# Start of a streaming-encoder kernel: x in two loads, a halved first weight chunk, the memory tokens later, matmuls of the identity first

## The edit

The load of x becomes two loads of 512 columns, each with a semaphore of its own. TensorE runs eight matmuls of the identity by itself into bank 7 before it waits for x, and transposes each half of x when that half is there. The first chunk of weights becomes two chunks of 256 rows, so that the first block has three chunks (256, 256 and 512 rows). ScalarE and VectorE split x tiles 0 and 1, then chunk 0, then x tiles 2 and 3, then chunks 1 and 2. The memory tokens are loaded after three chunks in place of one, and transposed after the second chunk, which is the same place in the product as before.

```diff
--- before.py
+++ after.py
@@ -62,6 +62,8 @@
     def add_block(name, w, col, cols, ck=CK):
         rows = w.shape[0] // P
         sizes = [min(ck, rows - k) for k in range(0, rows, ck)]
+        if not chunks:
+            sizes = [CK // 2, CK // 2, CK]
         blocks[name] = (len(chunks), sizes, cols)
         k = 0
         for n in sizes:
@@ -443,12 +445,19 @@
                 m.then_inc(filled[5], 1)
 
             pe.wait_ge(sem("ident_made"), 1)
-            pe.wait_ge(sem("x_in"), 16)
-            transposes("0x", X, KT, 0)
+
+            for _ in range(8):
+                nc.tensor.matmul(bank[7][:, 0:P], ident[:, :], ident[:, :], start=True, stop=True,
+                                 skip_group_check=True)
+            for half in range(2):
+                pe.wait_ge(sem(f"x_in{half}"), 16)
+                transposes(f"0x{half}", X[:, :, half * W:(half + 1) * W], KT // 2, 2 * half)
+                for q in range(2):
+                    fillings[f"0x.{2 * half + q}"] = fillings[f"0x{half}.{q}"]
 
             def mem_transposes(c):
 
-                if c == 0:
+                if c == 1:
                     pe.wait_ge(sem("mem_in"), 16)
                     transposes("m", mem_tok, KT, 4)
 
@@ -820,9 +829,12 @@
 
         @block.sync
         def _(sp):
-            sp.dma_start(X[:, :, :], x[0].rearrange("(t p) d -> p t d", p=P)).then_inc(sem("x_in"), 16)
+            for half in range(2):
+                col = slice(half * W, (half + 1) * W)
+                sp.dma_start(X[:, :, col], x[0][:, col].rearrange("(t p) d -> p t d", p=P))\
+                  .then_inc(sem(f"x_in{half}"), 16)
             for c, (src, n, cols) in enumerate(chunks):
-                if c == 1:
+                if c == NSPL:
                     sp.dma_start(mem_tok[:, :, :], mem[0].rearrange("(t p) d -> p t d", p=P))\
                       .then_inc(sem("mem_in"), 16)
                 if c >= NRAW:
@@ -1050,9 +1062,9 @@
                 unused[0] += 1
                 nc.scalar.activation(warm[:, c:c + 1], ones[:, 0:1], func)
 
-            def split_to(key, hi):
-
-                for q in range(4):
+            def split_to(key, hi, tiles=range(4)):
+
+                for q in tiles:
                     b = wait_filled(act, f"{key}.{q}")
                     copy(hi[:, 2 * q:2 * q + 2, :].rearrange("p k t -> p (k t)"), b[:, :])\
                         .then_inc(sem("t_hi"), 1)
@@ -1080,7 +1092,9 @@
                 empties(copy(MV[:, 0, (blk - 2) * W:(blk - 1) * W], bank_of(f"{name}.0")[:, :]),
                         f"{name}.0")
 
-            split_to("0x", xT_hi)
+            split_to("0x", xT_hi, (0, 1))
+            split(0)
+            split_to("0x", xT_hi, (2, 3))
             split(NSPL - 1)
             split_to("m", mT_hi)
             for l in range(2):
@@ -1385,8 +1399,8 @@
                 dve.wait_ge(sem("t_hi"), t_hi[0])
                 empties(tt(dst, b[:, :], hi.bitcast(F32), ALU.subtract), key)
 
-            def split_to(key, hi, lo):
-                for q in range(4):
+            def split_to(key, hi, lo, tiles=range(4)):
+                for q in tiles:
                     flat = "p k t -> p (k t)"
                     rest(lo[:, 2 * q:2 * q + 2, :].rearrange(flat), bank_of(f"{key}.{q}"),
                          hi[:, 2 * q:2 * q + 2, :].rearrange(flat), f"{key}.{q}")
@@ -1454,7 +1468,9 @@
                 empties(copy(MV[:, 1, (blk - 2) * W:(blk - 1) * W], bank_of(f"{name}.1")[:, :]),
                         f"{name}.1")
 
-            split_to("0x", xT_hi, xT_lo)
+            split_to("0x", xT_hi, xT_lo, (0, 1))
+            split(0)
+            split_to("0x", xT_hi, xT_lo, (2, 3))
             split(NSPL - 1)
             split_to("m", mT_hi, mT_lo)
             dve.wait_ge(sem("masks0"), 1)
```

## The computation

```python
for i in range(DEPTH):                       # DEPTH = 2, 256 frames, D_MODEL = 1024
    mix = even_mixer(h, ...) if i == 0 else odd_mixer(h, ...)      # h @ w_in, attention, @ w_out
    h = layer_norm(ALPHA * h + mix, ...)
    h = layer_norm(ALPHA * h + memory_attention(h, mem, ...), ...)
    ffn = swiglu(h, ...) if i == 0 else moe_swiglu(h, ...)         # top 2 of 8 experts
    h = layer_norm(ALPHA * h + ffn, ...)
```

## The kernel as it stood

| | before |
|---|---|
| median of 3 runs | 1689.61 us (1689.59 to 1690.06) |
| the profiled execution: its own time | 1691.19 us |
| the profiled execution: its span in the trace | 1689.4 us |
| TensorE (PE) busy | 1626.8 us, 96% of the span |
| VectorE (DVE) busy | 1263.6 us, 75% |
| ScalarE (ACT) busy | 1035.0 us, 61% |
| mean DMA rate | 284 GB/s |
| mean granted TensorE clock | 0.985 of full speed |

### Profiler output for the unedited kernel

How to read it: one execution, slowest core, us unless ns; L and a number is a source line. 1 busy time by engine, 2 the same in 40 slices (tenths; PEclk the granted TensorE clock), 3 DMA queues, 4 the chain that set the end, 5 groups by cost and what they waited for, 6 DMA issues and landing times.

```text
span 1689.4 us, 21502 instructions
## 1 busy us (share of the span) xinstructions
PE 1626.8 (96%) x7698; PEld 1344.8 (80%) x7698; DVE 1263.6 (75%) x1107; ACT 1035.0 (61%) x926; POOL 103.6 (6%) x121
## 2 busy tenths in 40 slices
PE   7999989999999998899999999999999999999996
PEld 6787768888787787688888888888888888888775
DVE  5576555555655574698898888889889888988996
ACT  4463535443435544377777777777777777777663
POOL 1002010000112210100000000000000000000110
PEclk9999999999999999899999999999999999999999
DMA  9525816556466453499999999999999999999992
GB/s 325 175 100 181 292 52 205 167 164 221 164 191 202 132 177 98 149 365 358 386 388 359 390 388 358 389 383 372 389 363 382 389 367 383 388 362 384 366 362 103
DMA packets 237815, 480.11 MB, mean 284 GB/s; under 512 B 8192, under 2 KB 11296, under 8 KB 237760
## 3 DMA queue, kind: packets, MB, share of 16 engines
q1 hardware_dynamic: 229456, 454.06, 75.2%
q0 software_dynamic: 6288, 21.63, 4.0%
q10 hardware_dynamic: 2016, 3.67, 0.6%
HBM read 473.54 MB, written 11.03 MB: 287 GB/s over the span
## 4 chain that ended last, share of the span: by engine, by line
PE 83%; DVE 7%; issue 6%; ACT 2%; DMA 1%; POOL 1%; DVEq 0%; ACTq 0%; POOLq 0%
PE bank L376 25%; PE bank L378 25%; PE bank L377 25%; PE bank L420 2%; PE bank L800 1%; DVE w_lo L1866 1%; DMA c_add<-gate_rows 1%; PE bank L652 1%; DVE w_lo L1380 1%; DVE X L1417 1%; DVE X L1426 1%; ACT w_hi L1030 1%; POOL c_add L878 1%; DVE stats L1406 0%; PE bank L631 0%
## 5 line engine op out<-in xcount | busy, mean ns | idle before, releaser
L1030 ACT ACTIVATE w_hi<-raw 128x2048 fp32r<-128x2048 f32 x321 | 608.7, 1901 | 262.8 <-PE bank L378 253.2
L1866 DVE TENSOR_TENSOR w_lo<-raw,w_hi 128x2048 fp32r<-128x2048 f32 x221 | 503.1, 2290 | 82.3 <-ACT w_hi L1030 78.5
L1380 DVE TENSOR_TENSOR w_lo<-raw,w_hi 128x2048 fp32r<-128x2048 f32 (+1 forms) x95 | 211.0, 2225 | 160.3 <-ACT w_hi L1030 159.7
L376 PE MATMUL bank<-w_hi,xe_hi 128*128 128x512 f32 x736 | 293.0, 398 | 1.5 <-DVE w_lo L1866 1.5
L378 PE MATMUL bank<-w_hi,xe_lo 128*128 128x512 f32 x736 | 288.0, 391 | 0.0
L377 PE MATMUL bank<-w_lo,xe_hi 128*128 128x512 f32 x736 | 287.3, 390 | 0.0
L376 PE MATMUL bank<-w_hi,xT_hi 128*128 128x512 f32 (+1 forms) x560 | 216.6, 387 | 8.3 <-DVE w_lo L1380 5.4
L377 PE MATMUL bank<-w_lo,xT_hi 128*128 128x512 f32 (+1 forms) x560 | 214.2, 383 | 0.0
L378 PE MATMUL bank<-w_hi,xT_lo 128*128 128x512 f32 (+1 forms) x560 | 214.1, 382 | 0.0
L378 PEld LDWEIGHTS bank<-w_hi,xe_lo 128*128 128x128 f32 x736 | 138.5, 188 | 29.9
L376 PEld LDWEIGHTS bank<-w_hi,xe_hi 128*128 128x128 f32 x736 | 138.6, 188 | 29.1 <-DVE w_lo L1866 1.9
(11 more groups left out here) (282 smaller groups left out, 2183.9 us busy)
## 6 DMA issues: line engine op xcount, KB each, us to landing
raw<-in_moe_w_gate_dram SPq DMA_DIRECT2D x96, 1024.0 KB, 8.8
raw<-in_moe_w_up_dram SPq DMA_DIRECT2D x96, 1024.0 KB, 8.3
raw<-in_moe_w_down_dram SPq DMA_DIRECT2D x96, 1024.0 KB, 7.3
raw<-in_mem_wkv_dram SPq DMA_DIRECT2D x16, 1024.0 KB, 5.0
raw_more<-in_moe_w_up_dram SPq DMA_DIRECT2D x16, 1024.0 KB, 8.6
raw_more<-in_moe_w_gate_dram SPq DMA_DIRECT2D x16, 1024.0 KB, 8.7
raw_more<-in_moe_w_down_dram SPq DMA_DIRECT2D x16, 1024.0 KB, 7.7
raw<-in_c_w_in_dram SPq DMA_DIRECT2D x12, 1024.0 KB, 5.1
```

What stands on the lines that cost most here:

```text
L376: nc.tensor.matmul(d, xh, hi[:, k, :], start=(first and k == 0), stop=False)
L1030: return nc.scalar.activation(dst, src, ACT.Copy)
L1380: tt(w_lo[s][:, 0:n], raw[c % NRAW][:, 0:n], w_hi[s][:, 0:n].bitcast(F32), ALU.subtract).then_inc(lo_made, 1)
L1866: tt(w_lo[s][:, :], raw_exp[r][:, :], w_hi[s][:, :].bitcast(F32), ALU.subtract).then_inc(lo_made, 1)
```

## Forecast, written ahead of the run

The prediction took the first 30 us to be bound by a serial chain, not TensorE's work. It summed 5 (earlier start) + 1 (clock) - 1 (second block's wait) = 5 us, forecasting 1684.7 us, range 1682.4 to 1687.3.

## On the chip

New time over old: 0.9983, so close to no change.

| | before | changed |
|---|---|---|
| median, run in turn on one chip | 1691.46 us (14 runs, 1689.59 to 1696.69) | 1688.65 us (14 runs, 1686.47 to 1691.64) |
| ratio, 95% interval | | 0.9983 (0.9976 to 0.9991) |
| span of the profiled execution | 1689.4 us | 1685.8 us |
| first weight chunk lands (1 MB before, half of it changed) | 10.4 us | 8.91 us |
| first matmul of the first block | 14.99 us | 11.51 us |

The kernel is faster by 0.17%, between 1.5 and 4.1 us by the interval. The landings are the issue time of the first `raw` load plus its time to landing. All starts and landings come from one profiled execution of each kernel.

A forecast was written before the change was run, and what follows sets the result against it.

The forecast's parts named there:

- the first product at about 10 us: Start of the first block: the first product was to start at about 10 us, 5 us earlier than 15.0.
- A start that comes earlier moves the end by as much: Whole kernel: later TensorE is 96% busy and nearly every wait hangs on it, so the end should move equally.
- two copies of x (1.0): Serial chain before the first product: two of ScalarE's four copies of x tiles go away, 1.0 us.
- half a weight copy (1.0): Serial chain before the first product: half of ScalarE's copy of the first weight chunk goes away, 1.0 us.
- half a subtraction (1.15): Serial chain before the first product: half of VectorE's subtraction for the first weight chunk goes away, 1.15 us.
- half of x's load (1.4): Serial chain's start: the second half MB of x, at 364 GB/s, no longer has to be awaited, 1.4 us.
- the 364 GB/s of a later stretch: DMA rate the prediction took for this stage, giving 1.4 us for the second half MB of x.
- x transposed until 8.39 us: Serial chain before the change: x lands at 5.85 us and is transposed until 8.39, then ScalarE copies.
- The matmuls of the identity lift the clock: 1 us counted: First matmuls, at half the clock: up to 2 us gained if the clock is lifted, nothing if it falls; 1 counted.
- The second block waits for its split, 1 us: Second block, pulled forward to about 25 us: ScalarE copies memory tiles (2.1 us) first, so its chunk is some 1 us late.

## Afterwards

### Why the prediction was right in direction and wrong in size

The main cause of the gain: the first product of the layer needs a smaller chunk of weights (512 KB in place of 1 MB), and the new order of the splits no longer puts all of x ahead of it. The first product starts at 11.51 us in place of 14.99, and the second block of weights at 26.48 in place of 30.01. Halving the chunk alone brought the start to 12.90 us; the new order, with the matmuls of the identity and the later memory tokens, to 12.10; the halves of x to 11.51.

The main cause of the shortfall: the prediction put the first product at about 10 us, and the first chunk landed too late for that, at 8.91 us. The DMA rate fell from some 390 to between 46 and 140 GB/s for 1.5 us because of three tiny loads that GpSimd issues at the start (`sinks`, 32 bytes to each of 128 partitions, and two parameters of a gate in pieces of 64 bytes). With the two gate loads moved away the dip stayed. With all three moved away the chunk landed at 7.4 us, the first product started at 10.26 and the second block at 25.16, 4.85 us earlier than before.

- **A start that comes earlier moves the end by as much.** Not shown. The one pair of traces agrees, 3.5 us at the first product and 3.6 at the end, but by luck. Between them the lead went down and up. These rows, of layer 0's down projection and of the experts' first products (minimum, median and maximum ns, then first and last start in us), are first of the kernel before and then of the changed one:

```profile
L376 PE MATMUL bank<-w_hi,hT_hi x88: 389/389/476, 378.9 to 438.6; 128*128 128x512 f32 x88
L376 PE MATMUL bank<-w_hi,xe_hi x736: 389/389/628, 714.7 to 1632.7; 128*128 128x512 f32 x184
```

```profile
L378 PE MATMUL bank<-w_hi,hT_hi x88: 389/389/476, 377.7 to 437.4; 128*128 128x512 f32 x88
L378 PE MATMUL bank<-w_hi,xe_hi x736: 389/389/632, 711.1 to 1629.4; 128*128 128x512 f32 x184
```

  The lead is 1.2 us at 378 us and 3.6 at 711. The granted clock in a stretch of idle gaps was 0.74 (127 to 147 us) against 0.83 for the same work before, and 0.77 (703 to 708 us) against 0.58. The changed kernel without its matmuls of the identity started both blocks at the same times within 0.02 us; its lead was 1.4 us at 378 and 0.4 at 714, and its profiled execution ended at 1690.9 us, 5.1 us after the changed kernel's and 1.5 after that of the kernel before. One kernel's own runs differ in the same way: of 32 runs of the kernel before, the eleven with a mean granted clock of 0.989 or 0.990 took 1689.15 to 1690.79 us, the five with 0.982 or 0.983 took 1691.97 to 1697.42. What makes the clock differ from run to run, no run shows. The timed gain of 1.5 to 4.1 us cannot be told from 3.5.

- **What the chain loses: two copies of x (1.0), half a weight copy (1.0), half a subtraction (1.15), half of x's load (1.4).** This is the step that failed. The terms come to 4.55 us, which the prediction took as 5; the first product came 3.48 us earlier. The copy (1.92 to 1.06 us) and the subtraction (2.30 to 1.24) shrank by 1.9 us together, near the 2.15 said. The copies of x and its load left the chain, but the weights' landing took their place, so that the copy of the weights began 1.54 us earlier and not 2.4. Half of x's load was worth 1.1 us by itself (landed at 4.7 us, the whole at 5.85). Before, the first chunk landed at 10.4 us and the copies of x ended at 10.45: two paths of nearly one length, and the chain of waits showed only the one that ended last. The prediction had no term for the landing of the weights, and the rate it used, the 364 GB/s of a later stretch, fell to 46 on the way. That the path of x was the other half of the story is shown by the kernel before with the small loads moved: its chunk came 1.8 us earlier and its first product 0.07. (The prediction also has x transposed until 8.39 us. That is where the first copy could begin; the transposes ran until 9.64.)

- **The matmuls of the identity lift the clock: 1 us counted.** They brought nothing to the starts: without them both were the same within 0.02 us. They do shorten the transposes (2.31 us against 3.65), which wait behind the weights anyway. With and without them TensorE then stood idle (4.0 and 3.1 us), began the product at 0.23 us per matmul, and fell to 0.43 us after 1 to 1.5 us. The block itself got 0.47 us shorter for another reason: it began before the clock fell, with six matmuls at 0.23 us ahead of some eight at 0.43, where before eleven at 0.43 came first. In the trace of the kernel before 0.43 us goes with a granted clock of 0.50 (15.0 to 19.5 us) and 0.23 us with 1.00 (24.4 to 30.0). The Trainium skill says in "TensorE: Matmul & The Clock Gate", section "Wait — 56ns, not 53.3ns?", that 512 columns start 426.7 ns apart at 1.2 GHz and 215.7 at 2.4; the trace agrees at the lower level and is a little above the page at the higher one.

- **The second block waits for its split, 1 us.** Right in kind: the memory tiles' copies now stand ahead of it, and it waited 0.42 us, with the 0.25 of issue within it. The 3.48 us at the first product and the 0.47 of the shorter block, less this wait, leave the 3.53 us at the second block.

- **The time.** 5 us were taken from 1689.61 us, the median of three runs within 0.5 us of each other. Over 14 runs the same kernel had 1691.46, up to 1696.69. The measured 1688.65 us lies above the range of 1682.4 to 1687.3 mostly by two errors: about 1.5 us of start not gained, and 1.9 us of a base that three runs had put too low. Against 1691.46 us the gain is 2.8 us.

What stays open: whether `sinks` holds up the other loads because its pieces are of 32 bytes or because all 128 read the same bytes of HBM; no run told these apart. Nor did a run leave the two gate loads early with `sinks` alone moved, or take the copies of x off the path with the chunk left whole.

### What to carry to other kernels

Before a path is taken off the chain, look up when its rivals end: here the weights landed within 0.1 us of the end of the copies that the chain named, so removing the copies alone could gain little. Here a load of a few kilobytes in tiny pieces slowed a stream of large ones to 46 to 157 GB/s for more than a microsecond, so issue such a load when nothing near the critical path is landing. Matmuls that only keep the clock up brought nothing to the start here, where a gap of 4 us followed them and the transposes. And one pair of traces is not enough to say that a start of a few microseconds reaches the end of a program of 1690.

### What the hardware showed that was not expected

`sinks`, 4 KB in 128 pieces, held up the other loads for more than a microsecond, on the queue of GpSimd's loads near 7 us and, in the changed kernel with the small loads moved, on that of the weights near 14. The weights' own packets of 2 KB fell with it: the rate of all loads was 46 to 140 GB/s in the first stretch and 139 to 214 in the second, against some 390 around them. The Trainium skill says in "DMA: Bandwidth & Descriptors", section "Specifications", that a transfer needs at least 512 bytes for the full rate; the pieces of 32 bytes are below that, and the traces show besides that larger transfers in flight beside them slow down too.

The granted clock of the first 20 us is not to be trusted by itself. The kernel before with the small loads moved shows a granted clock of 1.00 in this row, while the timeline has its matmuls 0.43 us apart there, the spacing that goes with 0.50 in the other traces (in the kernel before at 15.0 to 19.5 us):

```profile
17.00:18.00 1.00, 1.00 (x3) 0.76 (x3) 1.00 (x1) 1.00 (x1) 0.00 (x0) 1.00 1.00 371
```

The Trainium skill says in "TensorE: Matmul & The Clock Gate", section "Seeing it yourself", that the clock's trace events have been seen to be unreliable and should be cross-checked. Checked against the spacing of the matmuls, the column is wrong here.
